# Four seams of a two-layer trunk kernel: when the scatter's landing is awaited, the order of the last expert's rows, the place of expert 1's weight loads, the place of tile 0's norm

**Trace summary.** How to read it: one execution, slowest core, us unless ns; L and a number is a source line. 1 busy time by engine, 2 the same in 40 slices (tenths; PEclk the granted TensorE clock), 3 DMA queues, 4 the chain that set the end, 5 groups by cost and what they waited for, 6 DMA issues and landing times.

```text
span 2702.8 us, 44185 instructions
## 1 busy us (share of the span) xinstructions
PE 2498.5 (92%) x16914; PEld 1836.5 (68%) x16914; DVE 1208.3 (45%) x2626; ACT 634.6 (23%) x1403; POOL 729.1 (27%) x780
## 2 busy tenths in 40 slices
PE   6999999999898799999879999999989948999994
PEld 4888866665554487878668886666555526878773
DVE  1555445547774412122135554554677661122122
ACT  2444321122222111111034542212222211111111
POOL 0000044446230043333300002444542102333332
PEclk8999999999898799999989999999999968999997
DMA  8533321215343888787653333122244365887874
GB/s 301 185 134 131 110 91 63 74 68 181 120 159 115 323 295 281 273 303 266 190 180 127 127 105 124 69 83 76 87 165 145 127 225 182 287 288 268 306 244 158
DMA packets 224965, 475.31 MB, mean 176 GB/s; under 512 B 27726, under 2 KB 82094, under 8 KB 222382
## 3 DMA queue, kind: packets, MB, share of 16 engines
q1 hardware_dynamic: 204206, 416.63, 43.3%
q0 software_dynamic: 14336, 37.76, 5.6%
q10 hardware_dynamic: 6272, 18.87, 1.9%
HBM read 392.07 MB, written 81.15 MB: 175 GB/s over the span
## 4 chain that ended last, share of the span: by engine, by line
PE 89%; DVE 4%; DMA 3%; issue 2%; ACT 1%; POOL 0%; SPq 0%; POOLq 0%; DVEq 0%; ACTq 0%
PE bank L903 18%; PE bank L872 16%; PE bank L913 9%; PE bank L996 8%; PE bank L879 7%; PE bank L865 5%; PE bank L824 5%; PE bank L1095 3%; PE bank L853 3%; PE bank L858 2%; PE bank L919 2%; ACT work L1367 1%; PE bank L832 1%; PE bank L1286 1%; PE bank L950 1%
## 5 line engine op out<-in xcount | busy, mean ns | idle before, releaser
L903 PEld LDWEIGHTS bank<-work 128*128 128x128 f32 x4096 | 510.9, 192 | 16.6 <-issue 16.6
L903 PE MATMUL bank<-work 128*128 128x144 f32 x4096 | 512.1, 288 | 2.0 <-DVE work L1717 2.0
L1367 ACT ACTIVATE work<-bank 128x256 f32<-128x256 f32 (+6 forms) x604 | 230.2, 408 | 1140.5 <-PE bank L903 331.7
L872 PE MATMUL bank<-work 128*128 128x512 f32 (+1 forms) x1152 | 465.1, 555 | 13.5 <-ACT work L1367 6.5
L872 PEld LDWEIGHTS bank<-work 128*128 128x128 f32 x1152 | 214.2, 192 | 219.9 <-issue 204.2
L1717 DVE TENSOR_TENSOR work<-work 128x256 f32<-128x256 f32 (+10 forms) x588 | 323.5, 593 | 65.4 <-ACT work L1367 46.9
L1367 ACT ACTIVATE work<-work 128x256 f32<-128x256 f32 (+5 forms) x390 | 216.9, 590 | 431.2 <-DVE work L1872 188.6
L1717 DVE TENSOR_TENSOR work<-bank,work 128x144 f32<-128x144 f32 (+2 forms) x200 | 82.3, 419 | 520.7 <-ACT work L1367 513.9
L2476 POOL DMA_INDIRECT x_d<-work x128 | 168.0, 1312 | 435.5 <-DVE work L1965 406.2
L824 PE MATMUL bank<-cst,work 128*128 128x128 f32 (+2 forms) x1196 | 156.8, 271 | 91.1 <-DVE work L2222 30.0
L913 PE MATMUL bank<-work 128*128 128x512 f32 x512 | 236.6, 605 | 0.0
(11 more groups left out here) (186 smaller groups left out, 2604.4 us busy)
## 6 DMA issues: line engine op xcount, KB each, us to landing
work<-in_w_gate_dram SPq DMA_DIRECT2D x32, 2048.0 KB
work<-in_w_up_dram SPq DMA_DIRECT2D x32, 2048.0 KB
work<-in_w_down_dram SPq DMA_DIRECT2D x32, 2048.0 KB, 11.7
work<-in_w_ada_dram SPq DMA_DIRECT2D x32, 1024.0 KB, 5.5
work<-sum_d SPq DMA_DIRECT2D x18, 1024.0 KB, 5.5
work<-in_w_ada_dram SPq DMA_DIRECT2D x8, 2048.0 KB, 10.9
work<-in_w_in_dram SPq DMA_DIRECT2D x8, 2048.0 KB, 15.4
hT_d<-work SPq DMA_DIRECT2D x18, 512.0 KB, 4.0
```

Of the source, the lines that this page charges most:

```text
L872: mm = pe.matmul(bank[:, bk, 0:w.shape[-1]], h[:, ch, :], w[:, ch, :], start=(ch == 0), stop=(ch == DC - 1))
L903: mm = pe.matmul(bank[:, 4 + f, o:o + CAP_S + CAP_P], w[:, ch, f * P:(f + 1) * P], e_xt[:, ch, :], start=(ch == 0), stop=(ch == DC - 1))
L1367: return act.activation(out, in_, func, **kw)
```

**Old kernel.**

| what | before |
|---|---|
| time, median of 3 runs | 2702.46 us |
| lowest and highest run | 2702.3 and 2703.09 us |
| span of the profiled execution | 2702.8 us |
| TensorE busy | 2498.5 us (92%) |
| VectorE busy | 1208.3 us (45%) |
| GpSimd busy | 729.1 us (27%) |
| chain that ended last: PE, DVE, DMA, issue | 89%, 4%, 3%, 2% of the span |
| DMA bytes, mean rate | 475.31 MB, 176 GB/s |

**Computes.**

```python
for l in range(DEPTH):                                   # DEPTH = 2
    mod = silu(cond) @ w_ada[l] + b_ada[l]
    sh1, sc1, g1, sh2, sc2, g2 = split(mod, 6)
    h = rms_norm(x, norm1_g[l]) * (1 + sc1) + sh1
    x = x + g1 * mixer_block(h, ...)                     # h @ w_in, three recurrences, @ w_out
    h = rms_norm(x, norm2_g[l]) * (1 + sc2) + sh2
    x = x + g2 * expert_choice_ffn(h, ...)
return rms_norm(x, final_g)

def expert_choice_ffn(h, w_router, w_gate, w_up, w_down):   # 16 experts, D_EXPERT = 512
    gate, idx = top_k(softmax(h @ w_router) per expert, 2 * N / 16)   # 128 sample rows, 16 prompt rows
    xs = h[idx]
    ys = (silu(xs @ w_gate) * (xs @ w_up)) @ w_down * gate
    return zeros.at[idx].add(ys)
```

**Change tried.** Four edits. GpSimd no longer waits for the last scatter's landing nor drains before layer 1's first phase; the SyncE queue waits instead, for the prompt's quarters ahead of tile 0 and for the sample rows ahead of tile 1, and for both ahead of the final loads. In the last expert of a layer the down projection, the weighting and the scatter take the prompt's rows first. Expert 1's weight loads are issued after expert 0's gather has landed. In layer 0 the square, rstd, norm and transposes of tile 0 stand inside the setup, ahead of the first meeting.

```diff
@@ SyncE, start of a layer, expert phase, and final phase
                 if l:
+                    sp.wait_ge(sem["e_scp"], by("e_scp", l * NE))
+                    sp.sem_inc(tick, 1)
                     load_x(l, 0, l * NT + 1)
+                    sp.wait_ge(sem["e_sc"], by("e_sc", l * NE))
+                    sp.sem_inc(tick, 1)
                 load_x(l, 1, l * NT + 2)
...
-                for p in range(2):
-                    load_gate_up(l, p, p)
-                    load_down(l, p, p)
+                load_gate_up(l, 0, 0)
+                load_down(l, 0, 0)
+                sp.wait_ge(sem["e_xg"], by("e_xg", l * NE + 1))
+                sp.sem_inc(tick, 1)
+                load_gate_up(l, 1, 1)
+                load_down(l, 1, 1)
...
+            for name in ("e_scp", "e_sc"):
+                sp.wait_ge(sem[name], by(name, DEPTH * NE))
+                sp.sem_inc(tick, 1)
@@ TensorE, down projection and setup
-            def down(n, m, p):
+            def down(n, m, p, last=False):
...
+                if last:
+                    prompt_rows()
+                    token_rows(3, 0)
+                else:
+                    token_rows(3, 0)
+                    prompt_rows()
                 token_rows(7, 512)
...
                 columns(3).then_inc(sem["a_used"], 1)
+                if l == 0:
+                    turn_half(1, 0, 3)
+                    turn_half(1, 1, 2)
...
-                turn_half(n, 0, 3)
-                turn_half(n, 1, 2)
+                if l:
+                    turn_half(n, 0, 3)
+                    turn_half(n, 1, 2)
@@ ScalarE and VectorE, setup
+                    if i == 2 and l == 0:
+                        square_x(1)
...
                 if l == 0:
                     lower_bounds()
+                    norm_x(1)
@@ VectorE, weighting of the last expert
+                if last:
+                    prompt_rows(1)
+                    first_rows(2)
+                else:
+                    first_rows(1)
+                    prompt_rows(2)
@@ GpSimd, start of a layer, scatter and end of a layer
-                barrier(pool, l, 1)
-                with pool.Fori(0, NT) as t:
+                if l:
+                    pool.sem_inc(phase_end, 1)
+                    meet(pool, l, 1)
+                else:
+                    rstd(0, 1, 2, "p_ss", "p_rv", "p_rstd", "p_xn", 1)
+                    barrier(pool, l, 1)
+                with pool.Fori(int(l == 0), NT) as t:
...
                     quarter(0)
                     quarter(1)
+                    if last:
+                        quarter(2)
+                        quarter(3)
                     pool.wait_ge(sem["e_y"], by("e_y", n))
...
-                    quarter(2)
-                    quarter(3)
+                    if not last:
+                        quarter(2)
+                        quarter(3)
...
-                scatter(NE - 1, l * NE + NE)
-                pool.wait_ge(sem["e_sc"], by("e_sc", l * NE + NE))
-                pool.wait_ge(sem["e_scp"], by("e_scp", l * NE + NE))
-                pool.sem_inc(tick, 1)
+                scatter(NE - 1, l * NE + NE, last=True)
                 pool.sem_inc(phase_end, 1)
                 meet(pool, l, 6)
```

More of the change, by code:

```diff
@@ L914, in token_rows, with prompt_rows @@
                     mm.then_inc(sem["e_dn"], 1)
[L916 to L921, removed]
+                def prompt_rows():
+                    pe.wait_ge(sem["e_h"], by("e_h", n, 3))
+                    for f in range(FC):
+                        pe.wait_ge(sem["e_h"], by("e_h", n, f + 1))
+                        for g in range(4):
+                            mm = pe.matmul(bank[32 * g:32 * g + CAP_P, 6, 0:Q], e_h[:, f, CAP_S:], e_wd[p][:, f, Q * g:Q * (g + 1)],
+                                           start=(f == 0), stop=(f == FC - 1))
+                    mm.then_inc(sem["e_dn"], 1)
+                if last:
[4 more added lines that the diff above has]
+                    prompt_rows()
                 token_rows(7, 512)
@@ L1359, in _ @@
                 gate_up(l * NE + NE, (l + 1) * (NE // 2), 1)
-                down(l * NE + NE, (l + 1) * (NE // 2), 1)
+                down(l * NE + NE, (l + 1) * (NE // 2), 1, last=True)
                 barrier(pe, l, 6)
@@ L1385, in early @@
                         ev(small[:, 40:56], head_row[:, 16:32], ACT.Exp).then_inc(act_once, 1)
-                if l == 0:
-                    act.wait_ge(dve_once, 3)
-                    ev(a_lbt[:, 1:3, :], a_lbt[:, 1:3, :], ACT.Exp).then_inc(act_once, 1)
+                        if l == 0:
+                            act.wait_ge(dve_once, 3)
+                            ev(a_lbt[:, 1:3, :], a_lbt[:, 1:3, :], ACT.Exp).then_inc(act_once, 1)
+                    if i == 2 and l == 0:
+                        square_x(1)
             def square_x(n):
@@ L1621, in _ @@
                 n = l * NT + 1
-                square_x(n)
+                if l:
+                    square_x(n)
                 modulate_h(0, n, 0)
@@ L1951, in times_up, with weighted @@
                     tt(e_h[:, f, :], bank[:, 4 + f, 256:256 + CAP_S + CAP_P], e_sg[:, f, :]).then_inc(sem["e_h"], 1)
-            def weighted(e, n):
+            def weighted(e, n, last=False):
                 dve.wait_ge(sem["e_y"], before("e_y", n))
@@ L1960, in weighted, with first_rows, prompt_rows @@
                 dve.wait_ge(sem["e_jc"], by("e_jc", n))
[L1961 to L1966, removed]
+                def first_rows(i):
+                    dve.wait_ge(sem["e_dn"], by("e_dn", n, i))
+                    dve.scalar_tensor_tensor(out=e_y[:, 0:512], in0=bank[:, 3, :], scalar=e_g[:, 0:1],
+                                             in1=gate_row[:, 1, 1, 0:512], op0=ALU.mult, op1=ALU.mult).then_inc(sem["e_y"], 1)
+                def prompt_rows(i):
+                    dve.wait_ge(sem["e_dn"], by("e_dn", n, i))
+                    dve.scalar_tensor_tensor(out=e_yp[:, 0:Q], in0=bank[:, 6, 0:Q], scalar=e_g[:, 1:2],
+                                             in1=e_gq, op0=ALU.mult, op1=ALU.mult).then_inc(sem["e_y"], 1)
+                if last:
[4 more added lines that the diff above has]
+                    prompt_rows(2)
                 dve.wait_ge(sem["e_dn"], by("e_dn", n))
@@ L2089, in _ @@
                 n = l * NT + 1
-                norm_x(n)
+                if l:
+                    norm_x(n)
                 modulate_h(0, n)
@@ L2247, in _ @@
                 times_up(l * NE + NE)
-                weighted(NE - 1, l * NE + NE)
+                weighted(NE - 1, l * NE + NE, last=True)
                 barrier(dve, l, 6)
@@ L2462, in gather, with scatter @@
                         .then_inc(sem["e_xg"], 16)
-                def scatter(e, n):
+                def scatter(e, n, last=False):
                     if not isinstance(e, int) or e > 0:
@@ L2471, in scatter @@
                     pool.wait_ge(sem["e_jc"], by("e_jc", n))
-                    pool.wait_ge(sem["e_y"], by("e_y", n, 2))
+                    pool.wait_ge(sem["e_y"], by("e_y", n, 1 if last else 2))
                     pool.sem_inc(tick, 1)
```

**After the run.** The edit saved 0.77% of the run time.

The changed kernel takes 2681.56 us (median of four runs, 2679.96 to 2683.11) against 2702.52 us of the kernel before in the same job: 20.96 us less, a ratio of 0.9923 with a 95% interval of 0.9909 to 0.9937.

A forecast was written before the change was run, and what follows sets the result against it. Between the layers PE's chain was taken to run out, a serial tail of scatter, landings, drain and load setting the order. Savings of 14 + 2.5 + 4.5 + 2.5 = 23.5 us gave 2679 us, range 2673 to 2686.

The forecast's parts named there:

- the seam between the layers: Between layers 0 and 1: tile 0's load goes out near 1344.0 instead of 1358.18, 14 us less.
- layer 0's first gather: Layer 0's first gather, 6.41 us: moving expert 1's weights behind it frees 2.5 us, nothing in layer 1.
- Setup: Setup: tile 0's norm moves beneath the wait for the modulation's slabs, 4.5 us less if x lands in time.
- End of layer 1: End of layer 1: no drain; two quarters behind the token scatter go, its larger landing shows; about 2.5 us less.
- The strongest way to the other side: Each layer's remaining 14 experts wait about 1 us each, ending near 2704 us with a weight-bound setup; no own chance given.

**Why the prediction was right, and where its terms were off.**

The prediction was 2679 us, 23.5 us less, within 2673 to 2686; measured were 2681.56 us, 20.96 us less. The direction and the sum hold, the sum in part by luck: the seam between the layers gave 2.1 us more than forecast, and that made up for most of the 2.5 us forecast for layer 0's first gather, which gave nothing in the profiles. **The main cause is the seam between the layers: TensorE waits 16.14 us less there, 63.54 to 47.40 us from the last expert's gate and up to layer 1's projections.** The marks of that stretch, before and then after (the last expert's gate and up, and the first forget projections of layer 1):

```profile
1315.54 15.68 PE bank L903 x128
...
1379.08 7.16 PE bank L865 x64
```

```profile
1311.41 15.68 PE bank L913 x128
...
1358.81 7.16 PE bank L875 x64
```

About 10 us of it are GpSimd's drain, about 6 us the order of the last expert's rows. With the drain alone taken out of the old kernel the seam was 9.87 us shorter and the time 7.99 us lower; with the drain alone put back into the changed kernel the seam was 10.42 us longer, and the kernel took 2692.71 us. With the old order of rows alone put back it was 6.25 us longer, and the kernel took 2688.57 us. That SyncE and no longer GpSimd awaits the landings was worth next to nothing by itself: without the drain and with the old order of rows the seam is 53.67 us where GpSimd waits and 53.65 where SyncE does.

*Seam, forecast 14 us, measured 16.1.* The forecast counted tile 0's load to go out after the sample rows' descriptors were made. In the changed kernel GpSimd has reported to both meetings by 1337.5, before that scatter's descriptors are made (1337.58 to 1339.15), and the load goes out at 1337.90, 0.15 us after the prompt's last quarter landed. So the descriptors are no term of the seam: 2 us better. The quarters' landing comes last, but by little: SyncE is through the meetings at 1337.6 and sees the landing at 1337.76. Quarters that land sooner still would gain less than 0.2 us, as an estimate from these two times.

*Layer 0's first gather, forecast 2.5 us, measured nothing in the profiles.* This step failed. It held that the gather is slow because expert 1's weights are in the queue with it. With those weights moved behind it, it still took 5.66 to 7.01 us in four profiles, against 6.41 to 6.67 in three without. From the gather's issue to the end of the first gate and up it is 28.54 us before and after. With expert 1's weights alone issued early again the changed kernel took 2683.95 us; its ratio to the kernel before has nearly the same interval, so the times neither show a gain nor exclude one of 1 or 2 us. Windows of the kernel before and of the changed kernel with only tile 0's norm put back behind the meeting show why (columns: stretch, its length, then the busy time of PE, PE's weight loads, DVE, ACT and POOL with counts, granted clock, DMA share, GB/s); in the latter the gather runs from 907.04 to 914.05:

```profile
905.00:910.00 5.00, 0.00 (x0) 0.00 (x0) 1.24 (x12) 0.00 (x0) 2.40 (x4) 0.50 1.03 406
```

```profile
905.00:910.00 5.00, 0.00 (x0) 0.00 (x0) 0.00 (x0) 0.00 (x0) 2.11 (x2) 0.50 1.04 408
910.00:914.00 4.00, 0.00 (x0) 0.00 (x0) 0.00 (x0) 0.00 (x0) 0.00 (x0) 0.50 0.65 251
```

The first line is the kernel before, the other two the kernel with expert 1's weights behind. At the gather's issue the DMA engines are full in both, at 406 and 408 GB/s. In the second SyncE issues nothing between 898.5 and 914.1, and yet its queue moves 2.84 MB from 904 to 914: what was issued before the gather, the next layer's slabs from 868.2 and then expert 0's weights from 887.5, is enough to fill the engines. In layer 1, where no slabs are loaded, the gather takes 3.50 us after and 3.92 before. That it would be as quick in layer 0 without the slabs was not tested. The Trainium skill, page "DMA: Bandwidth & Descriptors", section "Queues, rings and completion order", says that each DMA engine takes turns between the queues that have work for it; that fits: the gather from GpSimd's queue takes 6.4 us on average beside SyncE's queue in layer 0, and 3.5 us in layer 1. What little came sooner (0.75 us in one profile) was lost to TensorE's clock: the first gate and up started at 1.2 GHz (a granted clock of 0.50) both times, and took 18.91 instead of 18.16 us, with a granted clock of 0.52 from 1.2 to 6.2 us behind its start, against 0.66 before.

*Setup, forecast 4.5 us, measured 3.84 between the profiles of the two kernels, 2.6 between the means of the seven profiles with and without it, 1.9 to 3.0 in time.* With tile 0's norm alone put back behind the meeting the changed kernel took 2684.58 us, 3.0 more, or 1.9 more when each is taken against the kernel before of its own job. The mechanism held: the norm of tile 0 vanished from the chain, and its first projection started at 37.10 instead of 43.07. But the gain did not reach the next tile. Windows of the changed kernel, PE alone:

```profile
core 0: us, PE busy (x), PEclk, DMA share, GB/s
31.00:37.00 6.00, 4.37 (x32) 0.78 1.05 386
37.00:43.00 6.00, 5.90 (x29) 0.53 1.04 392
43.00:49.00 6.00, 5.25 (x32) 1.00 1.14 344
```

The DMA engines are full throughout. Tile 1's rows are asked for 4.09 us sooner (35.61 against 39.70) and are squared 0.70 us sooner (44.52 against 45.22), since what SyncE had asked for before them was still on its way: the last of it, a constant asked for at 26.63, landed 16.6 us later, near 43.2, and tile 1's rows at 44.49. The Trainium skill, page "DMA: Bandwidth & Descriptors", section "Queues, rings and completion order", also states that descriptors of one queue are taken up in order on each engine, and these are all of SyncE's queue; that order of landing agrees, and so do the 8.88 us beside 3.60 us for tile 0's load between the layers, a load of the same size. And the first projections now fall into a stretch with a granted clock of 0.53, so that 32 matmuls take 6.46 us instead of 5.29.

*End of layer 1, forecast 2.5 us, measured 1.3 from the last gate and up to the end, 0.64 of it ahead of the final load.* The mis-sized term is the sample rows' landing: 6.01 us from issue, near 4 in the forecast. In the old order the two quarters behind the scatter landed 6.53 us after its issue, so they hid most of it. The other 0.7 us is no gain of the change: the final load took 13.78 us in the profile before and 13.08 after, but 13.04 in the kernel before with the drain alone gone. The profile's 1.57 us for that instruction are no measure of the transfer; the Trainium skill, page "Perfetto Trace Analysis", section "DMA Instruction — SWDGE (GPSIMD)", says that the profiler's end there is the end of making descriptors, and the 6.01 us beside 1.57 agree.

*Not forecast: layer 1's body, 2.9 us in the two profiles.* Between the seam and layer 1's experts the changed kernel is 2.93 us shorter, and no edit acts on most of that stretch. 2.1 us of it lie around one place, where TensorE's granted clock fell to 0.50 (1.2 GHz) during a wait of 3.25 us in the kernel before and stayed at 1.00 (2.4 GHz) through one of 3.24 us in the changed one (windows of before, then of after, PE alone); the other 0.8 us was not traced:

```profile
1676.00:1680.00 4.00, 4.00 (x6) 0.50 1.02 304
```

```profile
1656.00:1662.00 6.00, 6.00 (x15) 1.00 0.94 246
```

The 16 matmuls behind that wait took 10.17 us in the former and 7.11 in the latter. Other profiles of the changed kernel with one part undone have 7.10, 7.11, 8.80 and 10.11 us. So this part is no gain of the change, and the whole is of the size by which the runs of one kernel differ (2679.96 to 2683.11).

The strongest way to the other side, that the lost lead of expert 1's weights would make the experts wait, did not come up: from the first expert's gate and up to the last one's in layer 0 it is 378.57 us before and 378.74 after, in layer 1 378.21 and 378.22.

**What to carry to other kernels.**

Ask of each drain or meeting on the chain what the next phase really needs: here it was the 16 prompt rows out of 144 that the last expert scatters, and scattering those first, with the loader waiting for them alone, was worth 6 us, beside 10 us for the drain. Ask too where a drain can stand instead: this one's 9.68 us came back at GpSimd's next drain, but there TensorE had work and no engine waited. A transfer that is slow beside full DMA engines does not become fast when one of several transfers ahead of it is moved; look at the DMA share up to its issue and count all that is queued. Work moved forward into a stretch where the DMA engines are full or TensorE's clock is low gives back part of its gain at the next thing that is loaded.

**What was not expected of the hardware.**

GpSimd's drain between the layers took 9.22 us though every scatter had landed before it began (the last at 1348.52, the drain from 1348.80 to 1358.02, with no DMA engine moving anything from 1349 to 1358), and 10.97 us with a scatter just issued. In each of the five kernels without it GpSimd's next drain, some 210 us later, took 9.68 us, against 0.53 us in the two kernels with it. Its other drains between phases in the kernel before are short, at most 1.8 us; the line of the barrier's source (count, then shortest, median and longest in ns):

```profile
L377 POOLq DRAIN  x10: 46/1002/9212, 12.5 to 2197.2; - x10
```

So the long one is the first drain behind layer 0's loop of indirect transfers, wherever that drain stands, and it isn't a wait for their landing. Behind layer 1's loop GpSimd's first drain is the one at the kernel's end. It takes 10.6 to 10.9 us in all seven profiles; in the changed kernel:

```profile
L135 POOLq DRAIN  x1: 10922/10922/10922, 2667.1 to 2667.1; - x1
```

It ends at 2678.0, and the span at 2678.3, though no DMA engine moves anything after 2675.3 and SyncE is done at 2675.7. So over 2 us of this drain seem to lie on the path still, in both kernels, which the chain of waits doesn't show; a drain of GpSimd placed earlier, while it waits for the final loads, was not tested. What the drain does stays open. That what follows between the layers doesn't need it is shown by the changed kernel and by the old one with the drain alone gone, in which the next GpSimd instruction is not late. The other surprise is the clock: after waits of nearly equal length (3.25 and 3.24 us) TensorE was granted 0.50 (1.2 GHz) in one execution and 1.00 (2.4 GHz) in another at the same place, worth up to 3 us for 16 matmuls.
